# Eleven weight slots, a written-out first round of experts and a new final sum in a hybrid decoder layer

### What is the reference?

```python
# D_MODEL = 1024, SEQ = 256, BATCH = 1, 16 heads of 64, 32 experts, top 4, D_EXPERT = 1024, one layer
def hybrid_mixer(xn, w_in, ...):
    q, k, v, f_logit, x_rec, y_rec, g_logits = jnp.split(xn @ w_in, SPLITS, axis=-1)
    attn = forgetting_attention(q, k, v, log_sigmoid(f_logit + f_bias))   # causal, 16 heads
    rec = rg_lru(causal_dwconv(x_rec, conv_w, conv_b), ...) * gelu(y_rec)
    g_attn, g_rec = jnp.split(sigmoid(g_logits + gate_bias), 2, axis=-1)
    return (g_attn * (attn @ w_attn_proj) + g_rec * (rec @ w_rec_proj)) @ w_out

def moe_ffn(xn, router_w, router_b, w1, b1, w2, b2):
    top_vals, top_idx = lax.top_k(xn @ router_w + router_b, 4)
    gates = softmax(top_vals)
    # for each of the 32 experts e, over the tokens routed to it:
    #   h = x[tok] @ w1[e] + b1[e]                     # w1[e]: 1024 x 2048
    #   glu, lin = split(h); glu = min(glu, 7); lin = clip(lin, -7, 7)
    #   a = glu * sigmoid(1.702 * glu) * (lin + 1)
    #   acc[tok] += gate * (a @ w2[e] + b2[e])         # w2[e]: 1024 x 1024

x = x + hybrid_mixer(rmsnorm(x, norm1_scale), ...)
x = x + moe_ffn(rmsnorm(x, norm2_scale), ...)
return rmsnorm(x, final_norm_scale)                    # (1, 256, 1024) float32
```

### What was edited?

The expert weights get eleven slots in the first round instead of eight: the six of the ring and five of arena rows, for which the arena grows from twelve rows to fourteen, its rows are reordered, and small tiles move to a tile of their own or onto one another's places. The first chunks are loaded earlier, two of them between mixer chunks. The first round is written out on SyncE and TensorE instead of looping; on the other engines fifteen pairs stay a loop and the last is written out. The first two chunks of the first pair and the last six of the last pair are loaded "fine": a chunk holds half of the rows for both experts instead of all of the rows for one. In the last pair TensorE puts the residual on four banks, and the last scatter accumulates there; ScalarE and VectorE share the squares; the output leaves over two queues. The gather for a pair after the last is gone, and in the second layer's matmuls the order of the two inner loops is exchanged.

```diff
+DEPTH = 11
+FIRST_SLOT_OF = [(10, 6, 5, 8, 7, 2, 0, 3, 1, 4, 9)[n % DEPTH] for n in range(EP * PAIR_CHUNKS)]
-G0_ROUND, G1_ROUND = 1 + EP * G0_PAIR + 2, 1 + EP * G1_PAIR + 2
+G0_ROUND, G1_ROUND = EP * G0_PAIR, EP * G1_PAIR
+FINE_FROM = W1_CHUNKS - 2
+FINE_TO = 2
...
+        ROWS = {0: 0, 2: 1, 3: 2, 6: 3, 4: 4, 5: 5, 9: 6, 10: 7, 1: 8, 11: 9, 7: 10, 8: 11}
+        xnH = place("xnH", ROWS[1] * ROW, [P, DC, T])
+        recL = place("recL", ROWS[3] * ROW, [P, DC, T])
+        mergedH = place("mergedH", ROWS[8] * ROW, [P, DC, T])
...
+        arena = sb("arena", [P, 14, ROW])
...
+        unread = by_token(row(4))
+        scaled_x = by_token(row(3))
+        y_whole = row(3)[:, NB:2 * NB]
+        fnb = ring[:, 2, 0:D]
...
+        small = sb("small", [P, 3072])
...
-        def expert_slot(odd, j):
-
-            n = SLOT_OF[odd * PAIR_CHUNKS + j]
+        def slot_number(r, i, odd, j):
+
+            return FIRST_SLOT_OF[i * PAIR_CHUNKS + j] if isinstance(r, int) else SLOT_OF[odd * PAIR_CHUNKS + j]
+
+        def slot(n):
+
             return ring[:, n, :] if n < R else \
-                arena[:, 2 * n - 5:2 * n - 3, :].rearrange("p a b -> p (a b)")
+                arena[:, 2 * n - 8:2 * n - 6, :].rearrange("p a b -> p (a b)")
...
+            def load_fine(s, j, i):
+
+                dst = slot(s).rearrange("p (e n) -> p e n", e=2)
+                if j < W1_CHUNKS:
+                    first = 2 * P * (j // 2)
+                    src = moe_w1[0, bass.ds(i * 2, 2), first:first + 2 * P, :].rearrange("e (p k) n -> p e k n", k=2)
+                else:
+                    first = 4 * P * ((j - W1_CHUNKS) // 2)
+                    src = moe_w2[0, bass.ds(i * 2, 2), first:first + 4 * P, :] \
+                        .rearrange("e (p a k) n -> p e a (k n)", a=2, k=2)
+                sp_.dma_start(dst, src[:, :, j % 2, :]).then_inc(slot_full[s], 16)
+
+            def wait_used(g, j):
+
+                if j < W1_CHUNKS - 2:
+                    if isinstance(g, int) and g == 0:
+                        sp_.wait_ge(w1_used, j + 1 if j < FINE_TO else FINE_TO // 2 + (j // 2 + 1))
+                    else:
+                        sp_.wait_ge(w1_used, g * (W1_CHUNKS // 2 - 1) + (FINE_TO // 2 + j // 2 + 1))
+                elif j < W1_CHUNKS:
+                    sp_.wait_ge(hidden_full, g * 4 + 4)
+                elif j < PAIR_CHUNKS - 2:
+                    sp_.wait_ge(w2_used, g + 1)
+                else:
+                    sp_.wait_ge(y_full, g * 2 + 2)
+
...
+            def first_load(n):
+
+                i, j = divmod(n, PAIR_CHUNKS)
+                if n >= DEPTH:
+                    wait_used(*divmod(n - DEPTH, PAIR_CHUNKS))
+                if (i == 0 and j < FINE_TO) or (i == EP - 1 and j >= FINE_FROM):
+                    load_fine(FIRST_SLOT_OF[n], j, i)
+                else:
+                    load(FIRST_SLOT_OF[n], j, i)
+
+            def load_final_scale(r):
+
+                sp_.wait_ge(hidden_full, (r + 1) * EP * 4)
+                sp_.dma_start(fnb, final_norm_scale.partition_broadcast(P)).then_inc(final_in, 16)
...
+            def next_expert_load(until):
+
+                for n in range(loaded[0], until):
+                    if n % PAIR_CHUNKS == SLOTS and n // PAIR_CHUNKS < EP - 1:
+                        sp_.wait_ge(bias_ready, n // PAIR_CHUNKS + 1)
+                        load_biases(sp_, bass.ds(n // PAIR_CHUNKS * 2 + 2, 2))
+                    first_load(n)
+                loaded[0] = until
+
+            loaded = [0]
             for first, col in enumerate(columns_of):
+                if first == CH_Y + 2:
+                    next_expert_load(1)
+                if first == CH_AP - 1:
+                    sp_.wait_ge(h_ready, DC)
+                    next_expert_load(2)
                 mix_chunk(first, w_in[0][:, col:col + NB])
...
-            def load_round(r):
-
-
-                if isinstance(r, int):
-                    for j in range(SLOTS):
-
-
-
-                        if j == 3:
-                            sp_.wait_ge(merged_ready, 4)
-                        else:
-                            wait_mix_chunk_used(sp_, (CH_AP - 1, CH_AP + 1, 17, None, 18, 18, 19, 19)[j])
-                        if j == 1:
-                            load_biases(sp_, slice(0, 2))
-                        load(j, 0, 0)
...
-                with sp_.Fori(0, EP // 2 - 1) as ii:
-                    for odd in range(2):
-                        load_rest(r, ii, odd)
-                        load_first(r, ii, odd)
-
-                load_rest(r, EP // 2 - 1, 0)
-                load_first(r, EP // 2 - 1, 0)
-                load_rest(r, EP // 2 - 1, 1, next_i=0)
...
+            wait_mix_chunk_used(sp_, CH_AP - 1)
+            next_expert_load(4)
+            wait_mix_chunk_used(sp_, CH_AP + 1)
+            load_biases(sp_, slice(0, 2))
+            next_expert_load(5)
+            wait_mix_chunk_used(sp_, CH_RP + 1)
+            next_expert_load(6)
+            wait_mix_chunk_used(sp_, CH_O)
+            next_expert_load(8)
+            wait_mix_chunk_used(sp_, CH_O + 1)
+            next_expert_load(EP * PAIR_CHUNKS)
+            load_final_scale(0)
             further_rounds(sp_, load_round)
 
-            for t, h, done, count in ((1, 0, fin_by_vector, 1), (0, 0, fin_by_scalar, 1),
-                                      (1, 1, fin_by_vector, 2), (0, 1, fin_by_vector, 3)):
-                cols = slice(h * NB, (h + 1) * NB)
-                sp_.wait_ge(done, count)
-                sp_.dma_start(out[0, t * P:(t + 1) * P, cols], xn2[:, t, cols]).then_inc(out_done, 16)
+            for t in range(TT):
+                sp_.wait_ge(fin_by_vector, t + 1)
+                sp_.dma_start(out[0, t * P:(t + 1) * P, NB:D], xn2[:, t, NB:D]).then_inc(out_done, 16)
...
+            def x_on_banks(t):
+
+                for half in range(2):
+                    mm(H[2 * t + half][:, :], ident[:], xs[:, t, half * NB:(half + 1) * NB], start=True, stop=False)
+
+            def last_scatter(r):
+
+                pe.wait_ge(yL_out, (r + 1) * 2 * EP + 1)
+                for t in range(TT):
+                    mm(H[2 * t][:, :], selT[:, t, :], yH[:, 0:NB], start=False, stop=False)
+                    mm(H[2 * t][:, :], selT[:, t, :], yL[:, 0:NB], start=False, stop=True).then_inc(x_full, 1)
+                pe.wait_ge(yL_out, (r + 1) * 2 * EP + 2)
+                for t in range(TT):
+                    mm(H[2 * t + 1][:, :], selT[:, t, :].bitcast(fp32), y_whole[:, :],
+                       start=False, stop=True).then_inc(x_full, 1)
...
+                        fine = (last_pair and k >= FINE_FROM) or (first_pair and k < FINE_TO)
+                        if fine:
+                            w = slot(slot_number(r, i, odd, k)).rearrange("p (e n) -> p e n", e=2)
+                            w = [w[:, e, :] for e in range(2)]
+                        else:
+                            w = [slot(slot_number(r, i, odd, k // 2 * 2 + e))[:, k % 2 * HID:(k % 2 + 1) * HID]
+                                 for e in range(2)]
+                        if fine or k % 2 == 0:
+                            for j in (k,) if fine else (k, k + 1):
+                                pe.wait_ge(slot_full[slot_number(r, i, odd, j)], slot_fill(r, i, odd, j))
...
+                    if last_pair:
+                        a0, a1 = a0 - 1, a1 - 1
+                    else:
+                        gather(g + 2)
...
+                        if last_pair:
+                            w = slot(slot_number(r, i, odd, W1_CHUNKS + m)).rearrange("p (e k n) -> p e k n", e=2, k=2)
+                            w = [w[:, e, :, :] for e in range(2)]
+                        else:
+                            w = [slot(slot_number(r, i, odd, pair_ + e))[:, m % 2 * 2 * D:(m % 2 + 1) * 2 * D]
+                                 .rearrange("p (k n) -> p k n", k=2) for e in range(2)]
+                        if last_pair or m % 2 == 0:
+                            for j in (W1_CHUNKS + m,) if last_pair else (pair_, pair_ + 1):
...
+                        if m < TT and last_pair:
+                            x_on_banks(m)
+                if isinstance(r, int):
+                    for i in range(EP - 1):
+                        pair(i, i % 2)
+                else:
+                    with pe.Fori(0, EP // 2 - 1) as ii:
+                        for odd in range(2):
+                            pair(pe.snap(ii * 2 + odd), odd)
+                    pair(EP - 2, 0)
+                pair(EP - 1, 1, last_pair=True)
+                last_scatter(r)
...
+                for q, (t, half) in enumerate(((0, 0), (0, 1), (1, 1))):
+                    act.wait_ge(x_full, r * 2 * TT + (1, 3, 4)[q])
+                    fn(unread[:, t, half * NB:(half + 1) * NB], H[2 * t + half][:, :],
+                       ACT.Square, accum_out=sumsq[:, t, half:half + 1]).then_inc(squares_summed, 1)
...
```

(149 more changed lines are left out.)

212 lines of the change are left out of this document (109 added, 103 removed).

### What does the profiler show before the change?

One profiled execution on the slowest core, in us unless ns is written; L12 is line 12 of the kernel. 1 busy time (PEld: TensorE's weight loads), 2 busy tenths in 40 slices (PEclk: granted clock), 3 DMA queues, 4 the chain that ended last, 5 costly groups with the idle time before them and its releaser, 6 DMA issues.

```text
span 1263.2 us, 15348 instructions
## 1 busy us (share of the span) xinstructions
PE 1140.4 (90%) x6050; PEld 615.3 (49%) x6050; DVE 409.3 (32%) x680; ACT 267.2 (21%) x445; POOL 172.5 (14%) x89
## 2 busy tenths in 40 slices
PE   6899899999999999979898989898988989898985
PEld 6898788987444333434343443434343434343432
DVE  6998675265222111122122121211111122112123
ACT  6366565341021010102020110101010102020101
POOL 5343435450000000000000000000000000000000
PEclk9899899998999999999999999999999999999998
DMA  8444232487799999999999999999999999999991
GB/s 263 151 174 160 108 130 91 181 337 318 287 429 426 429 427 429 427 427 428 427 429 428 428 427 429 427 429 426 429 428 427 428 428 428 428 428 427 428 427 56
DMA packets 55608, 449.40 MB, mean 356 GB/s; under 512 B 8180, under 2 KB 10316, under 8 KB 31000
## 3 DMA queue, kind: packets, MB, share of 16 engines
q1 hardware_dynamic: 54104, 447.76, 85.3%
q10 hardware_dynamic: 1472, 1.20, 0.3%
HBM read 447.89 MB, written 1.05 MB: 355 GB/s over the span
## 4 chain that ended last, share of the span: by engine, by line
PE 57%; DMA 32%; DVE 4%; ACT 3%; issue 1%; SPq 1%; POOL 0%; DVEq 0%; ACTq 0%
PE bank L911 18%; DMA arena<-in_moe_w 16%; DMA ring<-in_moe_w 16%; PE bank L863 13%; PE bank L821 5%; PE bank L596 5%; PE bank L597 5%; PE bank L598 5%; PE bank L790 2%; PE bank L893 1%; ACT high_w L983 1%; ACT arena L1156 1%; DVE arena L1325 1%; PE bank L663 1%; SPq L404 1%
## 5 line engine op out<-in xcount | busy, mean ns | idle before, releaser
L863 PE MATMUL bank<-ring,arena 128*64 128x512 f32 x1536 | 470.2, 611 | 76.0 <-DMA arena<-in_moe_w 38.5
L863 PEld LDWEIGHTS bank<-ring,arena 128*64 128x64 f32 x1536 | 149.2, 140 | 360.6 <-issue 360.6
L863 PE MATMUL bank<-arena 128*64 128x512 f32 x512 | 234.6, 610 | 0.0
L911 PE MATMUL bank<-ring,arena 128*64 128x512 f32 x768 | 230.2, 597 | 0.0
L574 POOL TENSOR_TENSOR arena<-arena 128x512 f32<-128x512 f32 x32 | 44.1, 1378 | 899.3 <-ACT arena L1171 899.3
L1171 ACT ACTIVATE arena<-arena 128x512 f32<-128x512 f32 x32 | 20.2, 630 | 546.2 <-DVE arena L1546 546.2
L911 PEld LDWEIGHTS bank<-ring,arena 128*64 128x64 f32 x768 | 68.1, 137 | 132.1 <-issue 130.1
L335 POOL TENSOR_TENSOR low_w<-ring,high_w 128x2048 fp32r<-128x2048 f32 x20 | 99.1, 4958 | 141.3 <-ACT high_w L983 141.3
L1568 DVE SCALAR_TENSOR_TENSOR yL<-bank,slot_gate,yH 128x512 fp32r<-128x512 f32 x32 | 24.0, 750 | 289.7 <-ACT yH L1181 288.9
L596 PE MATMUL bank<-xnH,high_w 128*128 128x256 f32 x384 | 112.9, 294 | 4.8 <-issue 4.3
L911 PE MATMUL bank<-arena 128*64 128x512 f32 x256 | 115.0, 597 | 0.0
(11 more groups left out here) (217 smaller groups left out, 1151.2 us busy)
## 6 DMA issues: line engine op xcount, KB each, us to landing
ring<-in_moe_w SPq DMA_DIRECT2D x144, 2048.0 KB, 26.1
arena<-in_moe_w SPq DMA_DIRECT2D x48, 2048.0 KB, 29.7
ring<-in_w_in SPq DMA_DIRECT2D x13, 2048.0 KB, 7.7
ring<-in_w_attn_proj SPq DMA_DIRECT2D x2, 2048.0 KB, 7.7
ring<-in_w_rec_proj SPq DMA_DIRECT2D x2, 2048.0 KB, 7.6
ring<-in_w_out SPq DMA_DIRECT2D x2, 2048.0 KB, 8.8
ring<-in_w_in SPq DMA_DIRECT2D x2, 1024.0 KB, 6.6
arena<-in_x SPq DMA_DIRECT2D x2, 512.0 KB, 3.6
```

Of the source, the lines that this page charges most:

```text
L863: last = mm(H[b][s, :], xgT[:, k, s], w[e][:, k % 2, b * NB:(b + 1) * NB], start=False, stop=(k == W1_CHUNKS - 1))
L911: last = mm(Y[half][s, :], actT[:, k, s], w[e][:, k % 4, half * NB:(half + 1) * NB], start=False, stop=(k == DC - 1))
```

### What were the times without the change?

| quantity | value |
|---|---|
| median of three runs | 1264.54 us |
| the profiled execution: its own time, its span | 1264.94 us, 1263.2 us |
| TensorE matmul busy | 1140.4 us (90%) |
| VectorE, ScalarE, GpSimd busy | 409.3, 267.2, 172.5 us |
| moved by DMA, mean rate | 449.40 MB, 356 GB/s |
| share of DMA in the chain that ended last | 32% |
| loads of expert weights | 192 of 2048 KB |

### What did the forecast say?

Weight traffic over the DMA engines sets the pace; 14.7 us from the three-chunk lead, 2.2 us net from fine loads less the residual, and 7 us from the tail, together 24 us, give 1240.5 us, range 1233 to 1249.

### Faster or slower?

The edit saved 1.5% of the run time.

The changed kernel takes 1245.25 us, the median of four runs (1243.82 to 1245.55), against 1264.53 us before, now the median of four runs as well: a ratio of 0.9847 with a 95% interval of 0.983 to 0.9864, or 19.3 us less. Its profiled execution has a span of 1243.8 us, 19.4 us less than before.

A forecast was written before the change was run, and what follows sets the result against it.

The forecast's parts named there:

- the main term: Weight loads of the experts: staying ahead by three 2 MB chunks, 4.9 us each, saves 14.7 us.
- the tail: From 1247.20 us to the end: bank sums, shared squares and two output queues need 9 us instead of 16, 7 saved.
- The stream: Expert weight loads: 428 GB/s, 4.9 us a chunk, running without a gap once the first finely loaded slot is released, near 321 us.
- The written-out code: Strongest way to end slower: code fetches stretch a TensorE pair from 52 to above 60.5 us, about 1268 us; slower: chance 0.05.
- The fine loads of the last pair: End of the last pair's first layer: splitting the last chunks by row block saves 4.4 us of 8.72 us of matmuls.
- putting the residual on banks: Last pair: charged some 2 us against the 4.4 us from splitting by row block, 2.2 us net.

### Why was the prediction right on the main term and wrong on the tail?

**The outcome and its main cause.** The kernel became 19.3 us faster, 1245.25 us after 1264.53, where 1240.5 us had been forecast within 1233 to 1249. The main cause is the lead of three 2 MB chunks in a stream that is bound by weight traffic: with all else of the change kept, but the loads held to eight chunks ahead instead of eleven, the kernel took 1259.55 us. The lead is thus worth 14.3 of the 19.3 us; everything else of the change together made the kernel 4.5 us faster than the one before on the same chip, 1264.04 us.

**The stream: right in size, but not free of gaps.** The prediction said that from the first slot freed the loads run without a gap at 428 GB/s, 4.9 us a chunk, so three chunks more in the slots at that moment end the stream 14.7 us sooner. The rate held (427 GB/s from 800 to 1000 us), the idle stretch at 320 to 330 us mostly filled (334 GB/s instead of 53), and the run with a lead of eight gave back 14.3 us. The Trainium skill, "DMA: Bandwidth & Descriptors", section "Where 436 GB/s comes from", puts the ceiling of the 16 ports into SBUF at about 435 GB/s; the 427 and 428 GB/s here agree with a stream at that ceiling. The same section says that the HBM side, at about 358 GB/s, binds transfers between HBM and SBUF; the measured 427 GB/s of this one core are above that, so it is not what bound here. For the same bytes such a stream ends sooner only if it starts sooner or pauses less.

It still pauses: SyncE issued a load at 327.94 us and, for want of a free slot, the next at 337.37, and from 320 to 350 us the changed kernel moved 2.1 MB less than 427 GB/s would have (334, 305 and 428 GB/s in the three stretches of 10 us), 5.0 us of the stream. So "without a gap from the first slot freed" did not come true. At the last pair the traces show 13.0 us of lead, not 14.7. By 350 us the queue of the weight loads had carried 75.64 MB, against 69.06 before, which is a lead of 15.4 us at 427 GB/s; from 350 to 1180 us 1.08 MB less came over it than before, which takes 2.5 us back.

**The written-out code: right that it would not bind.** The way to a slower kernel was that fetching the code would stretch a pair on TensorE from 52 to above 60.5 us, for about 1268 us in all. (The two figures do not fit: sixteen pairs of 60.5 us from the first gather, which starts at 314.46 us before the change, end near 1282 us by themselves, an estimate from these rows.) The written-out code came with 0.43 MB more of fetches between 350 and 1180 us, 1.0 us at 427 GB/s, and the early pairs, which do not wait for weights, still follow one another every 52 us (their gathers start at 403.96 and 455.95).

**The fine loads of the last pair: right size, given back in part.** The prediction gave 4.4 us for splitting the last chunks by row block. With the last pair's loads alone put back to one expert a chunk, the wait of 2.70 us returned and the block behind it took 8.78 us instead of 7.07, 4.4 us together, but the kernel took only 2.1 us more (1247.36 us; 3.3 by the two profiled executions). Finely loaded, the weights come early enough that the first layer runs at full clock; then TensorE idles for 2.1 of the 3.7 us from 1209.2 to 1212.9, and the second layer's first block takes 5.0 us instead of 3.6. The prediction had not seen that the removed gather, 4.0 us of matmuls, had filled that stretch.

**The clock behind the idle stretch.** That block ran at a granted clock of 0.50 from 1213 to 1215 us, the lower of the two levels (1.2 of 2.4 GHz). With eight small matmuls that nobody reads put into the idle stretch, the clock stayed at 1.00, the block took 3.65 us again, and the kernel, with more work, took 1244.16 us, though the ranges of the runs overlap. The Trainium skill, "TensorE: Matmul & The Clock Gate", section "What's actually happening", says that "the default state is throttled, and activity releases the throttle"; these two traces agree, 5.02 against 3.65 us. Not every idle stretch lowers the clock, however: with the last pair's loads put back to one expert a chunk, TensorE idled much the same from 1214.0 to 1217.5 us and the next block ran at 1.00; there the clock had been at 0.50 from 1206 to 1209 us, behind the wait for weights.

**The tail: the failed step.** The tail is what runs behind the second layer of the last pair; the new one sums on banks, shares the squares between two engines and stores over two queues. The prediction let it save 7 us, 9 instead of 16, and charged 2 us for putting the residual on banks. With the whole old tail put back and the rest of the change kept, the kernel took 1244.28 us, no more than with the new one: the new tail is worth nothing net. Both terms were mis-sized. The tail from the end of the second layer takes 11.4 us new and 13.8 us old, 2.4 us saved instead of 7; from the prediction's own starting point, the copy of the first half of the result, it takes 13.1 us (1230.7 to 1243.8) instead of the 9 forecast. Up to the first store the sums did save 3.9 us, although the normalisation still waits for matmul, square, sum, root and reciprocal one after the other. But the output over two queues, counted as a gain, took longer: from the first store's issue to the end 6.0 us, against 4.5 with the one queue of the old tail, 1.5 us lost; no run changed the queues alone. And the residual matmuls take 2 x 1.9 = 3.8 us on TensorE, which by then waits for next to nothing, so nearly all of it moves the end, 2.5 us more than the bias matmuls (2 x 0.66 us) that stood there before. Without them, the residual then missing from the output, the second layer took 15.9 us instead of 19.5 in the trace, and the kernel 1242.34 us, 2.9 us less (1.0 us less if each is compared with the kernel before on its own chip). Missing from the forecast too was a gain that the tail does not need: the number of rounds is read into a VectorE register early; with the old tail put back, the idle stretch ahead of the mean is 0.25 us instead of the 1.55 us before.

**What stays open.** The lead (14.3 us) and the fine loads (2.1 us) leave some 3 us. The traces put it down to the gather and bias matmuls that the last pair no longer has and to the early register read; no run took these back alone. The forecast had not counted these 3 us, and it was luck that they made up for part of the tail: without them the time would have been near 1248 us (an estimate, 1245.25 + 2.9), just inside the range that ended at 1249. The 1.5 us of the lower rate that the code's bytes do not explain are open as well.

### What carries over to other kernels?

In a stream bound by transfers, count the chunks that are already in at the moment from which the loads never stop; each further one was worth about its transfer time here, 4.9 us (14.3 us for three). Then look for gaps that are left: 5.0 us of them were, and no run closed them. At the end of such a stream the bound changes engine: work moved onto TensorE behind the last weights is paid nearly in full, so price it against what it replaces, matmul by matmul. And look for what fills the gap before work is taken away: an emptied stretch on TensorE can hand its saving back through the clock, as 1.4 us were here. Nor should a second output queue be counted as a gain unmeasured: here the end came 6.0 us behind the first store's issue with two queues and 4.5 us with one.

### What was not expected of the hardware?

- Adding eight unread matmuls made a block of the last pair quicker: granted clock 1.00 instead of 0.73 from 1210 to 1215 us, 3.65 instead of 5.02 us for the next block.
- Four stores of 256 KB in quick succession over two queues took 2.7 to 4.3 us from issue to landing, median 3.3; the same four over one queue before, 2.1 to 2.7, median 2.5. The last landing, not the first issue, ends the kernel.
- VectorE idled 1.55 us between the last square sum and the mean, where its code read the number of rounds and branched on it; the timeline gives it only as "issue". With the read ahead of the pairs it was 0.25 us.
